# Attention ramps reordered, and the two directions' exponentials of the state-space stage added on VectorE

### Which lines change?

It has five parts.

1. **Convolution (kind A).** `rope` is cut into `rope_products` and `rope_finish`. The last tile's rope no longer stands ahead of `conv_taps(4)`: its products go behind `conv_start(6)` and its end behind `conv_start(7)`.
2. **Attention start, kind A.** `pair_scores(1)` moves ahead of the last token tile of the projection, right behind `pair_scores(0)`. The transposes of pair 0 move from step 2 to step 1 and those of pair 1 from step 3 to step 2; `turn_query(3)` goes behind the transposes of pair 0 and into bank 3. ACT and DVE follow in their lists.
3. **State-space stage, kind A.** DVE adds the two directions in `mixer(w)`, ahead of its product, instead of POOL. PE's exponents run one further ahead: exponent 2 goes ahead of the first states, into bank 0; iteration w then makes exponents 2w+3 and 2w+4. Three of the `out_rows` go behind the last `y_products`.
4. **Windowed attention start, kind B.** Bank 2 is opened one step earlier, ahead of scores 1, and pair 0 is transposed in step 1. ACT takes the exponentials of pair 0 ahead of the second half of the `b_vb` eviction.
5. **Start of the differential stage, kind B.** Its scores 0 go ahead of the last products of the windowed attention, `diff_max(0)` and `diff_exp(0)` follow into those loops. On DVE `diff_max(0)` now stands ahead of `normalise(3)` and of `out_lo(3)`; on ACT `diff_exp(0, 0)` and `diff_exp(0, 1)` stand ahead of `out_hi(3)`.

```diff
@@ ACT, state-space stage
-  nc.scalar.activation(A[f"a_e{w % 2}{d}"][:, :], bank[E_BANKS[u % 2]][:, :], ACT.Exp).then_inc(dec_ready, 1)
+  nc.scalar.activation(A[f"a_e{w % 2}{d}"][:, :], bank[exponent_bank(u)][:, :], ACT.Exp).then_inc(dec_ready, 1)
@@ ACT, attention of kind A
-                for i in range(20):
-                    if i == 1:
-                        for m in (4, 5):
-                            turned_hi(m)
+                pair_exp(lay, 0, 0, 512, probs)
+                pair_exp(lay, 0, 1, 512, probs)
+                pair_exp(lay, 1, 0, 512, probs)
+                pair_exp(lay, 1, 1, 512, probs)
+                turned_hi(4)
+                pair_copy(lay, 0, 512, pts)
+                turned_hi(5)
+                for i in range(2, 20):
...
@@ ACT, kind B
-                for half in range(2):
-                    evict_pair(g0 + 7, half, lambda t: B["b_vb"][:, t, :])
+                evict_pair(g0 + 7, 0, lambda t: B["b_vb"][:, t, :])
...
+                for par_ in range(2):
+                    pair_exp(lay, 0, par_, window(0)[1] * P + 1, probs)
+                evict_pair(g0 + 7, 1, lambda t: B["b_vb"][:, t, :])
+                pair_copy(lay, 0, window(0)[1] * P, pts)
+                for i in range(1, 20):
...
+                    if i == 18:
+                        diff_exp(0, 0)
+                        diff_exp(0, 1)
                     if i >= 7 and i % 4 == 3:
                         out_hi(lay, (i - 7) // 4, B["b_on"], B["b_ot_hi"])
@@ DVE, convolution
                 conv_start(5)
-                rope_a(3)
                 conv_taps(4)
                 conv_start(6)
+                last_tile = products_a(3)
                 conv_taps(5)
                 conv_start(7)
+                finish_a(3, last_tile)
                 split_lo(g0 + 9)
@@ DVE, state-space stage
                 def mixer(w):
                     c, g = divmod(w, 2)
-                    dve.wait_ge(both_ready, 8 * lay + w + 1)
+                    dve.wait_ge(dec_ready, 16 * lay + 2 * w + 2)
+                    e, e_back = A[f"a_e{w % 2}0"][:, :], A[f"a_e{w % 2}1"][:, :]
+                    nc.vector.tensor_tensor(e, e, e_back, ALU.add)
+                    dve.drain()
@@ DVE, attention of kind A
                 pair_max(lay, 0)
+                pair_max(lay, 1)
                 take_gate()
-                for m in (4, 5):
-                    turned_lo(m)
-                for i in range(1, 19):
+                turned_lo(4)
+                pair_copy(lay, 0, 512, pts)
+                turned_lo(5)
+                for i in range(2, 19):
@@ DVE, kind B
                 window_max(0)
+                pair_copy(lay, 0, window(0)[1] * P, pts)
                 for i in range(1, 19):
...
+                    if i == 18:
+                        diff_max(0)
                     if i >= 6 and i % 4 == 2:
                         normalise(lay, (i - 6) // 4, B["b_r"], B["b_on"])
...
                 for i in range(20):
-                    if i < 16:
+                    if 1 <= i < 16:
                         diff_max(i)
                     if i == 0:
                         out_lo(lay, 3, B["b_on"], B["b_ot_hi"], B["b_ot_lo"])
@@ POOL
-                def both_sides(w):
-                    pool.wait_ge(dec_ready, 16 * lay + 2 * w + 2)
-                    e, e_back = A[f"a_e{w % 2}0"][:, :], A[f"a_e{w % 2}1"][:, :]
-                    nc.gpsimd.tensor_tensor(e, e, e_back, ALU.add).then_inc(both_ready, 1)
-                for w in range(8):
-                    both_sides(w)
-                    if w in (5, 7):
-                        group_factors(lay, (w - 5) // 2)
+                for c in range(2):
+                    group_factors(lay, c)
@@ PE, attention and state-space stage of kind A
                 def first_scores():
                     pe.wait_ge(t_free, base + 4)
                     pair_scores(lay, 0, False, query_rows, key_rows, False)
+                    open_bank(0, g0 + 10)
+                    open_bank(1, g0 + 10)
+                    pair_scores(lay, 1, False, query_rows, key_rows, False)
...
                 def exponents(u):
-                    j = E_BANKS[u % 2]
-                    if u >= 2:
-                        pe.wait_ge(dec_ready, 16 * lay + u - 1)
+                    j = exponent_bank(u)
+                    if u >= 3:
+                        pe.wait_ge(dec_ready, 16 * lay + (u - 2 if u < 5 else u - 1))
...
+                exponents(2)
                 pe.wait_ge(r_taken, 4 * lay + 4)
...
                     if w < 7:
-                        exponents(2 * w + 2)
                         exponents(2 * w + 3)
+                    if w < 6:
+                        exponents(2 * w + 4)
...
-                    if w >= 6:
+                    if w == 6:
                         pe.wait_ge(sm_ready, 4 * lay + 4)
-                        out_rows(1, 2 * w - 12)
-                        out_rows(1, 2 * w - 11)
+                        out_rows(1, 0)
                     y_products(w)
+                for k in range(1, 4):
+                    out_rows(1, k)
@@ PE, kind B: the scores of the differential stage become diff_scores(i);
@@ diff_scores(0) stands behind step 17 of the windowed attention
                 def second_scores():
                     for j in range(2):
                         open_bank(j, g0 + IN_B)
+                    open_bank(2, g0 + IN_B)
...
+def exponent_bank(u):
+    return 0 if u == 2 else E_BANKS[u % 2 if u < 2 else (u - 3) % 2]
...
-TURN_A = (5, 6, 7, 4, 7, 4, 5, 6, 5, 6)
+TURN_A = (5, 6, 7, 4, 4, 3, 5, 6, 5, 6)
```

More of the change, by code:

```diff
@@ L898, in rope, with rope_products @@
             def rope(count, t, H, col, sqs, m1, pieces, table, axes):
+                rope_finish(count, t, H, col, sqs, m1, rope_products(t, sqs, m1, pieces, table, axes))
+            def rope_products(t, sqs, m1, pieces, table, axes):
                 e = HD // axes // 2
@@ L918, in rope, with rope_finish @@
                                                     ALU.mult)
+                return parts
+            def rope_finish(count, t, H, col, sqs, m1, parts):
                 dve.drain()
@@ L1793, in pair_scores, with pair_attention @@
                         last.then_inc(s_done, 1)
-            def pair_attention(lay, windows, q_of, k_of, v_of, masked, probs, pts, between, behind):
+            def pair_attention(lay, windows, q_of, k_of, v_of, masked, probs, pts, between, behind, turn_step):
                 base = 32 * lay
@@ L2214, in turned, with diff_scores @@
                     pe.wait_ge(t_free, base + 6 + n)
+                def diff_scores(i):
+                    t, h = divmod(i, 4)
+                    if i >= 2:
+                        pe.wait_ge(de_done, 32 * l + 2 * (i - 2) + 2)
+                    ts_ = slice(t * P, (t + 1) * P)
+                    for n, (qt, kt) in enumerate(((h_mix_hi, kt_hi), (h_mix_hi, kt_lo), (h_mix_lo, kt_hi))):
+                        for c in range(2):
+                            rows = slice(c * HD, (c + 1) * HD)
+                            last = mm(bank[DS_BANKS[i % 2][c]][:, :], qt[rows, 4 + h, ts_], kt[rows, h, :],
+                                      start=(n == 0), stop=(n == 2))
+                            if n == 2:
+                                last.then_inc(ds_done, 1)
                 pair_attention(lay, True, query_rows, key_rows,
@@ L2226, in _ @@
                 for i in range(19):
-                    if i < 16:
-                        t, h = divmod(i, 4)
-                        if i >= 2:
-                            pe.wait_ge(de_done, 32 * l + 2 * (i - 2) + 2)
-                        ts_ = slice(t * P, (t + 1) * P)
-                        for n, (qt, kt) in enumerate(((h_mix_hi, kt_hi), (h_mix_hi, kt_lo), (h_mix_lo, kt_hi))):
-                            for c in range(2):
-                                rows = slice(c * HD, (c + 1) * HD)
-                                last = mm(bank[DS_BANKS[i % 2][c]][:, :], qt[rows, 4 + h, ts_], kt[rows, h, :],
-                                          start=(n == 0), stop=(n == 2))
-                                if n == 2:
-                                    last.then_inc(ds_done, 1)
+                    if 1 <= i < 16:
+                        diff_scores(i)
                     if 2 <= i < 18:
```

82 lines of the change are left out of this document (43 added, 39 removed).

### What did one profiled run look like?

The page is one execution under the profiler, slowest core; times in us unless marked ns, Lnnn a source line. Parts: engine busy times, 40 slices in busy tenths (PEclk is TensorE's granted clock), DMA queues, the critical chain, the costliest instruction groups (busy, mean ns, idle before and its releaser), DMA issues.

```text
span 2439.3 us, 30895 instructions
## 1 busy us (share of the span) xinstructions
PE 2389.9 (98%) x12492; PEld 1970.8 (81%) x12492; DVE 1427.6 (59%) x1950; ACT 934.6 (38%) x1468; POOL 274.7 (11%) x199
## 2 busy tenths in 40 slices
PE   8999999999999999999999999999999999999999
PEld 7777888888877788888887778888888777888887
DVE  6876444445587644343567766555466776645554
ACT  5574322223446532222444752222234475322222
POOL 2013100001200300000232410000012212000000
PEclk9999999999999999999999999999999999999999
DMA  5110222223211122222221112222232111222222
GB/s 188 69 36 28 94 104 88 102 90 118 88 70 36 35 89 101 104 89 101 104 88 69 36 35 94 96 104 93 97 108 99 53 36 53 87 104 87 104 91 99
DMA packets 31101, 205.32 MB, mean 84 GB/s; under 512 B 3440, under 2 KB 3568, under 8 KB 7408
## 3 DMA queue, kind: packets, MB, share of 16 engines
q1 hardware_dynamic: 30960, 203.35, 23.4%
HBM read 201.24 MB, written 2.10 MB: 83 GB/s over the span
## 4 chain that ended last, share of the span: by engine, by line
PE 89%; DVE 7%; ACT 1%; issue 1%; DVEq 1%; ACTq 0%; POOL 0%; DMA 0%; SPq 0%
PE bank L1656 26%; PE bank L1658 26%; PE bank L1657 26%; PE bank L1778 2%; PE bank L1839 2%; PE bank L1815 2%; DVE a_conv L1077 1%; DVE neg_max L1450 1%; PE bank L1761 1%; DVE b_p L1462 1%; PE bank L1826 1%; PE bank L2061 0%; PE bank L2259 0%; PE bank L2078 0%; PE bank L2235 0%
## 5 line engine op out<-in xcount | busy, mean ns | idle before, releaser
L818 DVE TENSOR_TENSOR w_lo<-w_raw,w_hi 128x2048 fp32r<-128x2048 f32 (+1 forms) x180 | 411.2, 2284 | 392.3 <-ACT w_hi L341 391.8
L1656 PE MATMUL bank<-h_ffn_hi,w_hi 128*128 128x512 f32 x1408 | 548.6, 390 | 0.0
L1658 PE MATMUL bank<-h_ffn_hi,w_lo 128*128 128x512 f32 x1408 | 547.8, 389 | 0.0
L1657 PE MATMUL bank<-h_ffn_lo,w_hi 128*128 128x512 f32 x1408 | 547.7, 389 | 0.0
L341 ACT ACTIVATE w_hi<-w_raw 128x2048 fp32r<-128x2048 f32 (+1 forms) x180 | 340.9, 1894 | 462.6 <-PE bank L1658 433.8
L1658 PEld LDWEIGHTS bank<-h_ffn_hi,w_lo 128*128 128x128 f32 x1408 | 264.3, 188 | 55.3
L1657 PEld LDWEIGHTS bank<-h_ffn_lo,w_hi 128*128 128x128 f32 x1408 | 264.3, 188 | 54.7
L1656 PEld LDWEIGHTS bank<-h_ffn_hi,w_hi 128*128 128x128 f32 x1408 | 264.3, 188 | 54.4
L1656 PE MATMUL bank<-act_hi,w_hi 128*128 128x512 f32 x704 | 273.9, 389 | 0.0
L1657 PE MATMUL bank<-act_lo,w_hi 128*128 128x512 f32 x704 | 273.9, 389 | 0.0
L1658 PE MATMUL bank<-act_hi,w_lo 128*128 128x512 f32 x704 | 273.9, 389 | 0.0
(11 more groups left out here) (325 smaller groups left out, 3413.5 us busy)
## 6 DMA issues: line engine op xcount, KB each, us to landing
w_raw<-weights SPq DMA_DIRECT2D x184, 1024.0 KB, 4.8
w_raw<-weights SPq DMA_DIRECT2D x4, 544.0 KB, 3.8
w_raw<-weights SPq DMA_DIRECT2D x8, 256.0 KB, 6.2
residual<-x_in SPq DMA_DIRECT2D x8, 256.0 KB, 6.2
x_out<-residual SPq DMA_DIRECT2D x8, 256.0 KB, 2.0
cst<-consts SPq DMA_DIRECT2D x1, 966.0 KB, 9.3
par_b<-params_b SPq DMA_DIRECT2D x1, 627.0 KB, 10.2
par_a<-params_a SPq DMA_DIRECT2D x1, 244.0 KB, 2.6
```

The source lines that it names most:

```text
L818: nc.vector.tensor_tensor(w_lo[s][:, cols], w_raw[s][:, cols], w_hi[s][:, cols].bitcast(F32), ALU.subtract).then_inc(w_ready, 1)
L1656: mm(out, ahi, bhi, start=start, stop=False)
L1657: mm(out, ahi, blo, start=False, stop=False)
L1658: return mm(out, alo, bhi, start=False, stop=stop)
```

### What were the times without the change?

| | |
|---|---|
| median of 3 runs | 2444.28 us (2441.65, 2444.28, 2444.98) |
| profiled execution, its own time | 2441.04 us |
| span of its instructions | 2439.3 us, so 1.74 us lie around the span |
| PE busy | 2389.9 us, 98% |
| DVE busy | 1427.6 us, 59% |
| ACT busy | 934.6 us, 38% |
| POOL busy | 274.7 us, 11% |
| DMA | 84 GB/s in the mean |

### What did the forecast say?

PE bounds the kernel, busy 2389.9 of 2439.3 us. Kind A +0.2 and kind B +2.15 us a layer, two layers of each, sum to +4.7; from a mean of 2443.0 that gives 2447.7 us, range 2440 to 2453.

### What happened to the run time?

Change in run time: +0.34%.

| | before | changed |
|---|---|---|
| median of 7 runs each | 2441.65 us (2439.01 to 2444.98) | 2450.14 us (2449.16 to 2450.87) |
| span of the profiled execution | 2439.3 us | 2449.1 us |

The ratio is 1.0034, 95% interval [1.0022, 1.0045]: the changed kernel is slower by 8.5 us, more than the 0.2% that this measurement can tell. The forecast was 2447.7 us in a range of 2440 to 2453. The time lies in the range, 2.4 us above the forecast, and nearer to the rival "long low clock" (+8.7) than to the likeliest case (+4.7).

What follows compares the result with a forecast made beforehand.

Steps and rivals of the forecast that it cites:

- long low clock: Rival B: clock low for some 7 us of PE-bound work in both kind A layers, sum +8.7, 2451.7 us; chance 0.2.
- the likeliest case: The forecast itself: all parts of both kinds sum to +4.7 us, 2447.7 us; chance 0.4.
- Convolution: Kind A: rope cut and put later removes PE waits of 0.24 and 1.34 us; -1.6 us a layer.
- just as it ends: Convolution, kind A: split_lo(g0 + 9) comes 0.7 us earlier, PE reaches it 1.6 us earlier as it ends; nothing more won.
- Attention start: Kind A: waits of 0.56, 0.78 and 0.2 us go, a bank 2 wait of about 0.45 comes; -1.0 us a layer.
- State-space stage: Kind A: gains of 0.8 and 1.2 us against PE's 4.0 us stop at exponent 8; +1.3 us a layer.
- the 0.7 us taken off for short gaps: State-space stage, kind A: 0.7 us less a layer for work padded with short gaps before.
- One reason: State-space stage: additions on DVE, some 6 us a layer, cost nothing while PE is the later engine.
- The clock behind the stop: Kind A, behind exponent 8: some 7 us at half clock cost +1.5 us a layer, bounds 0 and +3.5.
- one fall and one idle gap of 2.21 us without one: Kind B: clock fell after idling at 1328 to 1329, not after 2.21 us before 1382.16; the 4.0 us stop exceeds both.
- Windowed start: Kind B: pair 0's transposes gain nothing and push scores 2, its copies delay pair 1; +0.45 us a layer.
- Differential start: Kind B: out_lo(3), behind out_hi(3), stands ahead of diff_max(1), whose later start carries to the end; +1.7 us a layer.

Runs made afterwards that it cites:

- fill_all: Changed kernel with unread matmuls filling PE's waits in the state-space stage, differential stage and two places of the windowed attention: 2441.39 us, ratio to before 1.0000.
- the two runs: pool_adds (additions back on POOL in the changed kernel), 2453.05 us, and before_dve_adds (additions on DVE in the kernel before), 2441.65 us.
- outlo_late: Changed kernel with DVE's out_lo(3) of kind B moved behind diff_coef(0): 2446.34 us, ratio to before 1.0025.
- before_dve_adds: Kernel before with only the eight additions of both directions a layer on DVE instead of POOL: 2441.65 us, ratio to before 0.9998.
- old_diff: Changed kernel with the start of the differential stage in the order of the kernel before: 2444.28 us, ratio to before 1.0012.
- best_fill: best_mix with a few unread matmuls in its remaining waits of kind B: 2431.07 us, ratio to before 0.9958.
- best_mix: Changed kernel with late Silu ahead of take_scores(1), out_lo(3) behind diff_coef(0), and the old windowed start: 2434.26 us, ratio to before 0.9966.
- pool_adds: Changed kernel with the additions of both directions back on POOL: 2453.05 us, ratio to before 1.0054.

### Why the prediction came out so

Shift against the kernel before, part by part, from the starts of the same instruction in the traces (minus is a gain; first and second layer of the kind). In fill_all the clock is up, so its column is the order alone, but for one number: the -1.1 also holds what the fall in the kernel before cost there. The last column holds order and clock. Short stretches between the parts, with shifts up to 0.2 us, are left out.

| part, up to | predicted, order | fill_all | changed | 
|---|---|---|---|
| convolution, turn of `a_kdup` | -1.6 | -0.9 / -1.0 | -0.9 / -1.0 |
| attention, last product | -1.0 | -1.2 / -1.2 | -1.2 / -1.2 |
| state-space, turn of `silu_z` | +1.3 | +1.3 / +1.3 | +3.8 / +2.6 |
| windowed start, first key's turn | +0.45 | -1.1 / +0.4 | 0.0 / +1.5 |
| rest of the attentions, turn of `b_dm` | +1.7 | +1.5 / +1.3 | +4.5 / +2.1 |

**Convolution: direction right, too large.** The two waits went, but one of 0.84 us for a weight's low half came in their place. The step in which PE reaches `split_lo(g0 + 9)` "just as it ends" was 0.8 us off.

```profile
108.16 0.50 PE L1684 MATMUL bank<-w_hi,h_mix_hi 128*128 128x512 f32 x1 [0.84 <-DVE w_lo L828]
```

**Attention start: right**, within 0.2 us. The new wait for bank 2 was forecast as 0.45 us and measured 0.41.

**State-space stage: right in mechanism.** PE's stop at exponent 8 was forecast as 4.0 us and measured 3.66, behind the operation that was named, and the sum of +1.3 is met in both layers with the clock up. That it is met so closely is in part luck: the stop was 0.34 us shorter, and the 0.7 us taken off for short gaps came to some 0.37 (waits of 0.41 and 0.25 us shrank to one of 0.29 us, where they were to stay the same), and the two errors cancel. The two table loads cost 1.28 us each and are followed 0.02 us later. By the Trainium skill's page "ScalarE: Activation LUTs", section "What ACT_TABLE_LOAD costs", which adds 1.38 us of drain to each switch, the stop would be 4.0 + 2 x 1.38 = 6.8 us, an estimate; this trace doesn't agree, and the measured 3.66 decides for the rows. One reason was incomplete: the additions on DVE aren't free. By the two runs they cost 0.6 us a layer in the old order, and save up to 2.4 in the new one, where POOL's would be on the path.

**The clock behind the stop: the step that failed, by its size and its places.** "I take +1.5 us a layer" was for kind A alone. It measured 2.5 us in the first layer (7 us at half) and 1.3 in the second (3.5 us at half): 3.8 against 3.0 in sum, and that is nearly right. But the clock fell in all four places of kind B as well, two stretches in each layer. The whole of it is the difference of the last two columns at the end: 9.80 - 0.16 = 9.6 us, where 3.0 were forecast. The kernel before pays some 1.5 us for its own fall (its windowed start in the first layer against the second: -1.1 against +0.4), so the comparison loses 8.1 us. I had read one fall and one idle gap of 2.21 us without one as saying that only a stop longer than both matters, and had given no clock term to the starts of kind B, whose waits the change rearranges.

Rival B, "long low clock", has nearly the measured total (+8.7), but by luck: it put 7.0 us of clock on kind A, which lost 3.8, and none on kind B, where the rest was lost.

**Windowed start: right** in the second layer. In the first, the kernel before has 7 us at half clock and the changed one 3.5, which would hide the same loss.

**Differential start: right in mechanism, and in size with the clock up** (+1.5 and +1.3 for +1.7). outlo_late shows that `out_lo(3)` ahead of `diff_max(1)` is the cause. With the clock the first layer lost 3.0 us more.

**The sum.** With the clock up, +0.15 us at the end and some 1.5 us for the fall that before has: +1.65, where the terms without the clock made +1.7. Clock included, the change cost 8.5 us between the medians against +4.7. The baseline was 1.35 us too high (2443.0; 7 runs have the median 2441.65), which took some of the error back. The forecast put half of the chance on "same" and 0.4 on "slower", and slower it was.

### What carries over to other kernels?

Before an order is changed so that one engine runs ahead, look at what else stands in the list of the engine that must free its buffer: here a Silu with two table loads, 3.6 us, was harmless for as long as nobody waited behind it, and could be moved into 5.6 us of idle time a few lines up. Price the clock at every place where PE waits, not behind the longest stop alone. And when a reordering gains and loses in several places, read or run each part by itself: the convolution and the attention start (by the traces; neither was run alone) and the state-space order were worth keeping, and with the Silu and `out_lo(3)` moved and the windowed start as it was they beat the kernel before by 0.3%, with PE's waits filled by 0.4%.

### What the chip showed beside that

The clock's fall isn't decided by the length of the wait alone. In the kernel before, 2.21 us of idle time ahead of scores 2 left the clock at 1.00; in before_dve_adds the clock fell to half in a wait of the same length at the same step. Its PE row, and its stretch from 1380 to 1388:

```profile
1381.14 0.79 PE L2230 MATMUL bank<-b_kt_hi,h_mix_hi 64*128 64x512 f32 x2 [2.21 <-ACT b_p L777]
```

```profile
1380.00:1388.00 8.00, 6.86 (x30) 4.87 (x30) 6.92 (x13) 5.66 (x17) 0.00 (x0) 0.57 0.00 0
```

The same stretch of the kernel before, where the clock stayed up:

```profile
1380.00:1388.00 8.00, 4.57 (x32) 3.24 (x34) 7.53 (x14) 5.77 (x16) 0.00 (x0) 1.00 0.00 0
```

In before_dve_adds the wait comes 1.0 us earlier. In old_diff it is 2.21 us long once more and comes 1.0 us later, and there the clock fell too:

```profile
1383.18 0.65 PE L2255 MATMUL bank<-b_kt_hi,h_mix_hi 64*128 64x512 f32 x2 [2.21 <-ACT b_p L764]
...
1382.00:1390.00 8.00, 6.66 (x36) 4.34 (x37) 7.08 (x14) 5.97 (x17) 0.00 (x0) 0.79 0.00 0
```

The Trainium skill's page "TensorE: Matmul & The Clock Gate", section "What's actually happening", says that the moment of the transition depends on where the work falls in a period that runs on by itself; these three waits are in line with that, but don't show it, as the kernels also differ in what PE did before. Either way a single trace can't promise that a gap is harmless, and a change of a microsecond far ahead can switch a loss on or off. The falls in the layers of the 14 traces lasted either about 3.4 or about 6.8 us. In the changed kernel, against fill_all, the short ones cost 0.9 to 1.3 us each and the long ones 2.5 and 3.0.

Filling PE's waits with matmuls that nobody reads cost nothing measurable and kept the clock at 1.00 in every filled place. best_fill took 3.2 us less than best_mix between the medians (2.0 by the ratios, within their uncertainty). best_mix's one execution with a mean clock of 1.000 took 2431.5 us, its two at 0.996 and 0.997 took 2435.9 and 2436.1; best_fill had 1.000 in all 5 and the median 2431.1.

POOL and DVE slow each other, but only in some pairs of operations. In the kernel before, a POOL addition ran beside a DVE operation that reads one operand from a PSUM bank, and neither was slower; beside one that reads both from SBUF, DVE's took 1.60 us instead of 0.69:

```profile
183.07 1.29 POOL L1590 TENSOR_TENSOR a_e<-a_e 128x512 f32<-128x512 f32 x1 [4.89 <-ACT a_e L642]
183.31 0.69 DVE L1183 TENSOR_TENSOR a_state<-a_state,bank 128x512 f32<-128x512 f32 x1
...
200.51 1.28 POOL L1590 TENSOR_TENSOR a_e<-a_e 128x512 f32<-128x512 f32 x1 [2.28 <-ACT a_e L642]
200.74 1.60 DVE L1219 TENSOR_TENSOR a_y<-a_y,sq 128x512 f32<-128x512 f32 x1
```

The DVE operation of 1.78 us is of the second sort, and takes 0.68 in the changed kernel, where POOL is still. Where DVE's operation began first, as in pool_adds, POOL's took 1.76 us and DVE's kept its 0.69. The Trainium skill's page "GPSIMD Engine Reference", section "1. Specifications", has the two engines share their way to SBUF, with contention where a DVE instruction reads two operands from it; these rows agree.
